# Moving top-k rounds, low parts and local orders in a decoder layer, and transposing x1 before its norm is known

## The chip, the cores and the metric

The kernel runs on 8 cores of one Trainium2 chip. The metric is the device time of one execution in microseconds, that of the slowest core; lower is better. Engines: PE (TensorE matmul), DVE (VectorE), ACT (ScalarE), POOL (GpSimd), SP (SyncE, which issues the DMAs). PSUM is PE's output memory, in eight banks; everything else lives in SBUF.

## The reference

One layer of a decoder, sequence 1024, width 1024, fp32:

```
mod = silu(c) @ ada_w + ada_b           # six rows of 1024: shift, scale, gate, twice
h = rms_norm(x, g0) * (1 + sc_m) + sh_m
proj = h @ w_in                         # q, kv latent, index q/k, z, conv input, dt, gates
y = sigmoid(g_att) * att @ w_o_att + sigmoid(g_ssd) * ssd @ w_o_ssd
    # att: each query keeps the 256 best keys by an index score (top-k), softmax over them
    # ssd: chunked state space model, 4 groups of 8 heads, y * silu(z), normalised by group
x1 = x + gt_m * rms_norm(y @ w_out, g1)
h2 = rms_norm(x1, g2) * (1 + sc_f) + sh_f
out = x1 + gt_f * rms_norm(square(relu(h2 @ w_up)) @ w_down, g3)
```

## The kernel before

Each core makes the 128 output rows of its own tile; what needs all 1024 tokens (the norm of x, its turned copy, the convolution, keys and states) every core does for itself, so there is no traffic between cores. A matmul of full accuracy is three: each operand is split in a high part (a cast to fp32r) and a low part (the rest), and PE multiplies high by high, low by high, high by low.

The work is a list of steps, `ORDER`, written out by hand. Each engine walks the same list and does its share of each step; semaphores tie them together. The steps that matter here:
- `U` 0 to 23: a convolution unit. PE multiplies 128 columns of `w_conv` with h (48 matmuls of 512 columns, for a full unit), ACT takes the first tap from PSUM, DVE the other three (L1453, L1455). Units come in six per group; the unit `6g+1` is short for most of them, since only the core's own 128 tokens are wanted (128x128 pieces). Short ones that matter: 7, 13, 19.
- `T` n: PE transposes unit n; DVE reads it (L1515, L1519, L1521), and PE's next `T` or `U` waits for that read.
- `G1` g, `G2` g: the local part of group g. In `G1` PE makes segment sums from `seg_hi` and `seg_lo`, turns the cross products; ACT copies `cross` (L1193), DVE masks `cb_tri` (L1531).
- `MF` 0 and 1, after U13 and U19: DVE adds up the bias of the second shift and scale (L1550) from bank 5. PE's `G1` 1 and 2 wait for that read (`mod_f_read`), as they write bank 5.
- The top-k of the index score is 64 operations of DVE, 32 times MAX8 and MATCH_REPLACE8 (L1427, L1429), shared out at the end of the steps in `TOPK_STEPS`, 3 or 4 to each.
- `Q`, `Z`, `GS`, `GA`, `OS`, `OA`, `WO`, `UP`, `DN`: products with streamed weights. A weight unit is 512 KB. ACT casts its high part (L1075), DVE subtracts for the low part (L603, `unit_low_part`), in four buffers (`PARTS`), so a step prepares the units four further on, each as PE lets a buffer go (`unit_used`). `next_units(step)` names them. The DMAs run 6 and later 13 units ahead.
- `CKT`, `QT`, `YT`, `TP`, `H2`, `UT`: transposes by PE, read back by DVE or ACT. They take turns in banks 6 and 7 (`turn_banks` waits for the read of the one before).
- `H2`: x1 is normalised, transposed and scaled. DVE writes x1 (L1659), ACT sums its squares (L1288) and takes the root (L1292), DVE makes the reciprocal and a diagonal matrix of it (`diag`, L1666), PE multiplies x1 by `diag` (which turns and scales at once), DVE applies gain and shift (L1616), ACT casts the high part, DVE makes the low part (L1620), and `UP` 0 can start.

In the prologue x is normalised and turned in eight slices; ACT copies slices 1, 2, 5, 6, 7 out of PSUM (L1030), DVE slices 3 and 4 (L1361, L1363), and ACT makes h from them, slice by slice.

Of the kernel before, what the change touches and what calls it, by code (L numbers as in the profile page):

```python
# [12 lines left out]
P = 128  # L13
# [201 lines left out]
def prod_count(use):  # L215
# [5 lines left out]

TOPK_OPS = 2 * (TOPK // 8)
TOPK_STEPS = [s for s in ORDER if s[0] == "U" and 4 <= s[1] < UNITS - 2 and not is_c(s[1])
              or s in (("G2", 0), ("G2", 1), ("G2", 2))]
# [28 lines left out]
def build_program(nc):  # L253
# [56 lines left out]
    diag = place("diag", [P, P], F32, H_AT + 56 * K)[:, :]  # L310
    h2 = place("h2", [P, D], F32, H_AT + 44 * K)
# [120 lines left out]
    with ctx:  # L432
        ps = ctx.enter_context(nc.psum_tensor("ps", [P, 8, 512], F32))

        def sem(name):
# [17 lines left out]
        root_ready, diag_made, xn_turned, xn_by_act, xn_by_dve, h_made, rest_in, mod_ready, small_split_by_dve = (  # L453
            sem(n) for n in ("root_ready", "diag_made", "xn_turned", "xn_by_act", "xn_by_dve", "h_made", "rest_in",
# [26 lines left out]
        unit_used, unit_rounded = sem("unit_used"), sem("unit_rounded")  # L481
# [7 lines left out]
        h2_made, h2_rounded, h2_split, diag_ready = (sem(n) for n in ("h2_made", "h2_rounded", "h2_split", "diag_ready"))  # L489
# [127 lines left out]
        def _(pool):  # L617
# [18 lines left out]
            def seg_low(g):  # L636
# [28 lines left out]
            for step in ORDER:  # L665
# [14 lines left out]
        def _(pe):  # L680
# [54 lines left out]
            for k in range(4, KT):  # L735
                pe.wait_ge(*((xn_by_act, 1), (xn_by_act, 2), (xn_by_dve, 1), (h_made, 1))[k - 4])
# [46 lines left out]
            for step in ORDER:  # L783
# [232 lines left out]
        def _(act):  # L1016
# [27 lines left out]
            xn_copy(2)  # L1044
            h_slice(0)
# [33 lines left out]
            for k in (5, 6, 7):  # L1079
                xn_copy(k)  # L1080
# [65 lines left out]
            for step in ORDER:  # L1146
# [41 lines left out]
                elif kind == "G1":  # L1188
# [3 lines left out]
                    act.wait_ge(cb_out, i + 1)  # L1192
# [8 lines left out]
                elif kind in ("Q", "Z", "GA", "GS"):  # L1201
                    units_high(step, 1)
# [45 lines left out]
                elif kind == "QT":  # L1248
                    act.wait_ge(turned, turned_to(step))
                    nc.scalar.copy(q_t[:, :], two(6)).then_inc(turn_read, 1)  # L1250
                    units_high(("Z", 1), 2)
# [42 lines left out]
                elif kind == "H2":  # L1294
                    units_high(step, 1)
# [498 lines left out]
```

## Time and profile before

| | before |
|---|---|
| median of 3 runs | 673.94 us (673.22 to 674.9) |
| profiled execution, its time | 674.79 us |
| its span, slowest core (6) | 673.0 us |
| spans of cores 0 to 7 | 667.1, 669.2, 671.5, 667.7, 664.7, 671.1, 673.0, 668.4 |
| PE busy on core 6 | 633.8 us (94%) |
| DVE, ACT, POOL busy | 514.7 (76%), 387.0 (58%), 144.7 us (22%) |
| mean granted TensorE clock, cores | 0.985 to 0.997 of full speed |

Rows of the trace are of core 6 if they name no other. A row of a timeline gives the start in us, the length, the engine, the line and its operands; the brackets give how long the engine had been idle, and what ended that.

### The profile page before, as it was taken

What the parts mean: (1) busy time and instruction counts of PE and PEld (TensorE: products, weight loads), DVE (VectorE), ACT (ScalarE), POOL (GpSimd) and SP (SyncE); (2) the same over time, 40 slices, a digit from 0 to 9 for tenths busy, and PEclk for the clock granted to TensorE, in tenths of its full rate; (3) what the DMA queues carried; (4) which work ended last, traced back from release to release, by engine and by line L of the source; (5) the groups of instructions that cost most, each with busy time, mean ns of one, the idle gap of its engine ahead of it and who ended that gap; (6) DMA issues with size and microseconds to landing.
All of it is one profiled execution on the core that took longest, in us unless ns stands there. A gap on an engine that the chain in (4) does not pass through costs nothing.

```text
span 673.0 us, 8386 instructions; the slowest of 8 cores (664.7 to 673.0 us)
## 1 busy us (share of the span) xinstructions
PE 633.8 (94%) x3146; PEld 521.0 (77%) x3146; DVE 514.7 (76%) x661; ACT 387.0 (58%) x475; POOL 144.7 (22%) x68
## 2 busy tenths in 40 slices
PE   5899899999998999999999999998999998999996
PEld 3888768888866888788878776886888876788885
DVE  1698559488589686877779798688966568999996
ACT  6665454553571445433450769577455667688884
POOL 0002131156644546546510110000010000000000
PEclk9899899999999999999999999999999999999999
DMA  8995130134443225515340499586474499599991
GB/s 237 336 341 183 57 119 8 41 114 157 131 132 114 93 97 186 178 40 168 106 135 1 140 284 332 193 294 194 116 248 163 132 329 351 194 299 341 329 334 73
DMA packets 32738, 123.20 MB, mean 183 GB/s; under 512 B 3637, under 2 KB 4149, under 8 KB 31418
## 3 DMA queue, kind: packets, MB, share of 16 engines
q1 hardware_dynamic: 32698, 122.67, 55.5%
q8 instruction: 25, 0.41, 0.3%
q14 instruction: 15, 0.12, 0.1%
HBM read 122.13 MB, written 0.52 MB: 182 GB/s over the span
## 4 chain that ended last, share of the span: by engine, by line
PE 66%; DVE 19%; ACT 6%; issue 4%; DMA 3%; POOL 2%; SPq 1%; DVEq 0%; ACTq 0%; POOLq 0%
PE ps L682 63%; DMA x_tm<-x_rows 2%; DVE conv L1453 2%; DVE top L1427 2%; DVE ada L1338 2%; DVE score L1429 2%; DVE part_lo L603 2%; PE ps L846 1%; POOL ada_sum L634 1%; DVE h_parts L1376 1%; DVE low_extra L603 1%; ACT part_hi L1075 1%; DVE conv L1455 1%; PE ps L930 1%; ACT conv L1159 1%
## 5 line engine op out<-in xcount | busy, mean ns | idle before, releaser
L682 PE MATMUL ps<-h_parts,xw_hi 128*128 128x512 f32 (+1 forms) x704 | 187.8, 388 | 1.9 <-DVE dt L1417 1.9
L1075 ACT CAST part_hi<-ring 128x1024 fp32r<-128x1024 f32 x136 | 140.6, 1050 | 30.6 <-PE ps L682 29.5
L682 PEld LDWEIGHTS ps<-h_parts,xw_hi 128*128 128x128 f32 x704 | 130.2, 191 | 26.3 <-issue 2.1
L682 PE MATMUL ps<-h_parts,xw_lo 128*128 128x512 f32 (+1 forms) x352 | 109.1, 384 | 0.0
L1453 DVE SCALAR_TENSOR_TENSOR conv<-ps,vec_sb,conv 128x1023 f32<-128x1023 f32 (+2 forms) x48 | 54.0, 1126 | 56.4 <-ACT conv L1159 55.6
L603 DVE TENSOR_TENSOR part_lo<-ring,part_hi 128x1024 fp32r<-128x1024 f32 x68 | 83.4, 1252 | 12.0 <-ACT part_hi L1075 11.0
L623 POOL TENSOR_TENSOR xw_lo<-xw_raw,xw_hi 128x1024 fp32r<-128x1024 f32 x24 | 57.4, 2394 | 149.4 <-ACT xw_hi L1059 149.4
L603 DVE TENSOR_TENSOR low_extra<-ring,part_hi 128x1024 fp32r<-128x1024 f32 x67 | 81.2, 1244 | 6.1 <-ACT part_hi L1075 5.4
L634 POOL TENSOR_TENSOR ada_sum<-ada_sum,ada_in_t 128x1024 f32<-128x1024 f32 x28 | 67.3, 2404 | 56.0 <-ACT ada_in_t L1065 54.6
L682 PEld LDWEIGHTS ps<-h_parts,xw_lo 128*128 128x128 f32 x352 | 67.4, 191 | 13.2
L1159 ACT ACTIVATE conv<-ps,vec_sb 128x1024 f32<-128x1024 f32 (+1 forms) x24 | 23.6, 984 | 60.4 <-PE ps L682 60.4
L1134 ACT ACTIVATE conv<-conv,vec_sb 128x1024 f32<-128x1024 f32 x16 | 18.4, 1152 | 44.1 <-DVE conv L1455 44.1
L1427 DVE MAX8 top<-score 128x8 f32<-128x1024 f32 x32 | 39.2, 1225 | 0.8
L1429 DVE MATCH_REPLACE8 score<-top,score 128x1024 f32<-128x1024 f32 x32 | 38.7, 1209 | 0.0
L682 PE MATMUL ps<-small_hi,h_parts 128*128 128x360 f32 x128 | 33.4, 334 | 3.2 <-DVE h_parts L1378 3.2
L1065 ACT ACTIVATE ada_in_t<-ada_in_t,c_act 128x1024 f32<-128x1024 f32 x28 | 31.0, 1141 | 6.5 <-DMA ada_in_t<-ada_rest 6.5
L682 PE MATMUL ps<-part_hi,own_hi 128*128 128x512 f32 x80 | 32.2, 402 | 1.6 <-DVE low_extra L603 1.3
L682 PE MATMUL ps<-part_hi,own_lo 128*128 128x512 f32 x80 | 31.2, 390 | 0.0
L1059 ACT CAST xw_hi<-xw_raw 128x1024 fp32r<-128x1024 f32 x24 | 24.9, 1040 | 10.0 <-PE ps L682 10.0
L1455 DVE SCALAR_TENSOR_TENSOR conv<-ps,vec_sb,conv 128x1021 f32<-128x1021 f32 (+1 forms) x24 | 27.0, 1126 | 0.9
L675 POOL TENSOR_TENSOR y_t_lo<-y_tm,y_t_hi 128x512 fp32r<-128x512 f32 x4 | 5.7, 1413 | 102.0 <-ACT y_t_hi L1229 102.0
L682 PE MATMUL ps<-part_hi,h_t_hi 128*128 128x512 f32 x64 | 25.3, 395 | 1.6 <-DVE h_t_lo L1620 1.6
(284 smaller groups left out, 1242.5 us busy)
## 6 DMA issues: line engine op xcount, KB each, us to landing
ring<-w_units SPq DMA_DIRECT2D x140, 512.0 KB, 7.1
ada_in_t<-ada_rest SPq DMA_DIRECT2D x32, 512.0 KB, 3.7
xw_raw<-w_conv SPq DMA_DIRECT2D x24, 512.0 KB, 4.6
ada<-ada SPq DMA_DIRECT2D x8, 1024.0 KB, 26.3
x_tm<-x_rows SPq DMA_DIRECT2D x8, 512.0 KB, 10.8
small_raw<-w_small SPq DMA_DIRECT2D x2, 720.0 KB, 20.8
w_uk_sb<-w_uk_t SPq DMA_DIRECT2D x1, 1024.0 KB, 10.0
w_uv_sb<-w_uv_r SPq DMA_DIRECT2D x1, 1024.0 KB, 8.8
```

Of the source, the lines that this page charges most:

```text
L603: engine.tensor_tensor(part_lo[s][:, :, :], ring_of(n)[:, :, :], part_hi[s][:, :, :].bitcast(F32), ALU.subtract).then_inc(unit_low[low_sid ...
L623: nc.gpsimd.tensor_tensor(xw_lo[s][:, :, :], xw_raw[s][:, :, :], xw_hi[s][:, :, :].bitcast(F32), ALU.subtract).then_inc(xw_split, 1)
L634: nc.gpsimd.tensor_tensor(ada_sum[b][:, :], ada_sum[b][:, :], ada_in_t[i % 2][:, :], ALU.add).then_inc(ada_added, 1)
L682: return nc.tensor.matmul(o, a, b, start=start, stop=stop)
L1059: nc.scalar.copy(xw_hi[u % 2][:, :, :], xw_raw[u % 2][:, :, :]).then_inc(xw_rounded, 1)
L1065: nc.scalar.activation(t if k else ada_sum[b][:, :], t, ACT.Copy, scale=c_act[:, k:k + 1]).then_inc(ada_scaled, 1)
L1075: nc.scalar.copy(part_hi[n % PARTS][:, :, :], ring_of(n)[:, :, :]).then_inc(unit_rounded, 1)
L1159: nc.scalar.activation(o, src, ACT.Copy, scale=vec[:, V_CW + TAPS * i + TAPS - 1:V_CW + TAPS * (i + 1)]).then_inc(tap_done, 1)
L1427: ve.max(top8[:, :], score[:, :]).then_inc(topk_step, 1)
L1429: ve.match_replace(score[:, :], top8[:, :], score[:, :], TAKEN).then_inc(topk_step, 1)
L1453: V.link(ve.scalar_tensor_tensor(o, src, w, o, ALU.mult, ALU.add))
L1455: ve.scalar_tensor_tensor(o, src, w, o, ALU.mult, ALU.add).then_inc(conv_done, 1)
```

## The change

- Prologue: ACT copies slices 3 and 4 as well.
- Top-k: the shares that stood at `G2` 0, 1 and 2 stand at units 7, 13 and 19, again 3 or 4 operations to each step.
- `G1`: ACT copies `cross` without waiting for DVE's `cb_tri`; DVE waits for ACT's copy instead, and `CKT` 1 waits for the last `cb_tri`.
- `seg_lo` of group 3 is made by DVE after its product at `Z` 0, not by POOL after `Q` 1.
- `Z` 1: ACT casts two high parts before `QT`'s copy and two after it (before: three and one). `OS` 0 and 1: DVE makes two low parts before `YT` 2 and 3 and two after (before: all four).
- `H2`: PE transposes x1 as soon as it is written, without `diag`; one matmul of ones by `diag` spreads the reciprocal roots over all partitions; DVE copies them (`root_row`) and scales by them; ACT adds the shift and casts, in 128x128 pieces, as does DVE for the low parts. The high parts of units 78 and 79 are cast by POOL, their low parts stand before and after the `H2` work, and `H2` 1 follows `H2` 0 directly.

```diff
+HIGH_BY_POOL = [n + PARTS for n in WEIGHT_UNITS["WO", 3]]
...
-TOPK_STEPS = [s for s in ORDER if s[0] == "U" and 4 <= s[1] < UNITS - 2 and not is_c(s[1])
-              or s in (("G2", 0), ("G2", 1), ("G2", 2))]
+TOPK_STEPS = [s for s in ORDER if s[0] == "U" and 4 <= s[1] < UNITS - 2]
...
@@ POOL @@
-                if step == ("Q", 1):
-                    pool.wait_ge(unit_used, last_unit(step))
-                    seg_low(NG - 1)
+                    if step == ("H2", 0):
+                        pool.wait_ge(unit_in[UNIT_SLOT[n]], 16 * arrivals(n))
+                        pool.wait_ge(unit_used, n - PARTS + 1)
+                        nc.gpsimd.tensor_copy(part_hi[n % PARTS][:, :, :], ring_of(n)[:, :, :]).then_inc(rounded_by_pool, 1)
...
@@ PE, CKT @@
+                    if i == 1:
+                        pe.wait_ge(cb_out, NG)
...
@@ PE, H2 @@
-                        pe.wait_ge(diag_ready, 1)
                         turn_banks(step)
+                    pe.wait_ge(x1_ready, i + 1)
                     for k in range(4):
-                        ins = mm(ps[:, 6 + i, k * P:(k + 1) * P], x1[:, (4 * i + k) * P:(4 * i + k + 1) * P], diag, start=True, stop=True)
+                        ins = nc.tensor.transpose(ps[:, 6 + i, k * P:(k + 1) * P], x1[:, (4 * i + k) * P:(4 * i + k + 1) * P], ident)
                     ins.then_inc(turned, 1)
+                    if i == 1:
+                        pe.wait_ge(diag_ready, 1)
+                        mm(ps[:, ROOT_BANK, 0:P], ones, diag, start=True, stop=True).then_inc(roots_spread, 1)
...
@@ ACT, G1 @@
-                    act.wait_ge(cb_out, i + 1)
...
@@ ACT, Z 1 and QT @@
+                        for n in next_units(step)[:2]:
+                            unit_high(n)
...
-                    units_high(("Z", 1), 2)
+                    for n in next_units(("Z", 1))[2:]:
+                        unit_high(n)
...
@@ ACT, H2 @@
-                    units_high(step, 1)
-                    units_high(step, 2)
-                    for j in (2 * i, 2 * i + 1):
-                        act.wait_ge(h2_made, 2 * j + 2)
-                        nc.scalar.copy(flat(h2_t[0][:, 2 * j:2 * j + 2, :]), h2[:, j * 2 * P:(j + 1) * 2 * P]).then_inc(h2_rounded, 1)
+                    for k in range(4 * i, 4 * i + 4):
+                        act.wait_ge(h2_made, k + 1)
+                        nc.scalar.activation(h2_t[0][:, k, :], h2[:, k * P:(k + 1) * P], ACT.Identity, bias=mod[:, k:k + 1]).then_inc(h2_rounded, 1)
...
@@ DVE @@
-                    low_parts(step, slice(0, 2) if kind == "GA" else slice(0, 4))
+                    low_parts(step, slice(0, 2) if kind == "GA" or step in (("OS", 0), ("OS", 1)) else slice(0, 4))
...
@@ DVE, G1 @@
-                    dve.wait_ge(turned, turned_to(step))
+                    dve.wait_ge(turn_read, TURN[step] + 1)
...
@@ DVE, x1 (between the variance and the root) @@
+                        low_parts(("H2", 0), slice(0, 1))
...
@@ DVE, after H2 1 @@
+                    low_parts(("H2", 0), slice(1, 2))
```

At the end of unit 13 DVE's program changes as follows. The rows are those of DVE from the read of the turned unit (`xw_tok`) over the short unit's taps (128x128) to the next unit; `mod` is the read of `MF` 0. Before:

```order
L1515 TENSOR_TENSOR xw_tok<-ps,w_dt 128x7x128
L1519 TENSOR_TENSOR xdt<-ps,dt 128x128
L1521 TENSOR_TENSOR xs_own<-ps,rows_sb 128x128
L1453 SCALAR_TENSOR_TENSOR conv_111<-ps,vec_sb,conv_111 128x128 x2
L1455 SCALAR_TENSOR_TENSOR conv_111<-ps,vec_sb,conv_111 128x128
L1550 TENSOR_TENSOR mod<-ps,vec_sb 128x8
L1453 SCALAR_TENSOR_TENSOR conv_110<-ps,vec_sb,conv_110 128x1023
```

Of the change, the same place:

```order
L1533 TENSOR_TENSOR xs_own<-ps,rows_sb 128x128
L1465 SCALAR_TENSOR_TENSOR conv_112<-ps,vec_sb,conv_112 128x128 x2
L1467 SCALAR_TENSOR_TENSOR conv_112<-ps,vec_sb,conv_112 128x128
L1439 MAX top_185<-score 128x8
L1441 MATCH_REPLACE score<-top_185,score 128x1024
L1439 MAX top_185<-score 128x8
L1562 TENSOR_TENSOR mod<-ps,vec_sb 128x8
L1465 SCALAR_TENSOR_TENSOR conv_111<-ps,vec_sb,conv_111 128x1023
```

Three top-k operations now stand before the read of `MF` 0.

After `G2` 0, on DVE as well (`seg_hi` is the last thing it does there, `xw_tok` to `xs_own` the read that PE's next step waits for). Before:

```order
L1544 TENSOR_TENSOR y_tm<-y_tm,xs_own 128x512
L1420 TENSOR_TENSOR seg_hi<-consts_sb,dta_own_hi 128x1024
L1429 MATCH_REPLACE score<-top_184,score 128x1024
L1427 MAX top_184<-score 128x8
L1429 MATCH_REPLACE score<-top_184,score 128x1024
L1427 MAX top_184<-score 128x8
L1515 TENSOR_TENSOR xw_tok<-ps,w_dt 128x7x128
```

Of the change:

```order
L1556 TENSOR_TENSOR y_tm<-y_tm,xs_own 128x512
L1432 TENSOR_TENSOR seg_hi<-consts_sb,dta_own_hi 128x1024
L1527 TENSOR_TENSOR xw_tok<-ps,w_dt 128x7x128
L1531 TENSOR_TENSOR xdt<-ps,dt 128x128
L1533 TENSOR_TENSOR xs_own<-ps,rows_sb 128x128
```

The four top-k operations between `seg_hi` and the read are gone.

At x1 and `H2`, DVE again (`h_74` is h2, `h_t_lo` its low part, `part_lo` and `low_extra` low parts of weight units). Before:

```order
L1663 TENSOR_SCALAR stat<-stat 128x1
L1665 RECIPROCAL stat<-stat 128x1
L1666 TENSOR_SCALAR diag<-consts_sb,stat 128x128
L1616 TENSOR_SCALAR h_74<-ps,gain,mod 128x128 x4
L1620 TENSOR_TENSOR h_t_lo<-h_74,h_t_hi 128x256 x2
L603 TENSOR_TENSOR part_lo_108<-ring_194,part_hi_106 128x1024
L603 TENSOR_TENSOR part_lo_109<-ring_77,part_hi_107 128x1024
L1616 TENSOR_SCALAR h_74<-ps,gain,mod 128x128 x4
L1620 TENSOR_TENSOR h_t_lo<-h_74,h_t_hi 128x256 x2
```

Of the change:

```order
L1696 TENSOR_SCALAR stat<-stat 128x1
L613 TENSOR_TENSOR part_lo_109<-ring_195,part_hi_107 128x1024
L1699 RECIPROCAL stat<-stat 128x1
L1700 TENSOR_SCALAR diag<-consts_sb,stat 128x128
L1650 COPY root_row<-ps 128x128
L1636 SCALAR_TENSOR_TENSOR h_75<-ps,gain,root_row 128x128 x4
L1643 SCALAR_TENSOR_TENSOR h_t_lo<-h_75,mod,h_t_hi 128x128 x4
L1636 SCALAR_TENSOR_TENSOR h_75<-ps,gain,root_row 128x128 x4
L1643 SCALAR_TENSOR_TENSOR h_t_lo<-h_75,mod,h_t_hi 128x128 x4
L613 TENSOR_TENSOR part_lo_110<-ring_78,part_hi_108 128x1024
```

One low part moved ahead of the reciprocal, the other behind all of `H2`, and the copy of the roots is new.

## Rows read from the trace of the kernel before

**Rows 1.** The waits of PE: total, times, longest (us):

```profile
PE ps L846 <- DVE xs_own L1521: 3.9, 3, 2.8
...
PE ps L930 <- DVE y_tm L1588: 1.8, 1, 1.8
...
PE ps L682 <- ACT cross L1193: 1.4, 1, 1.4
PE ps L682 <- ACT q_t L1250: 1.4, 1, 1.4
PE ps L682 <- DVE low_extra L603: 1.3, 2, 1.0
```

**Rows 2.** PE's timeline: start, length, work, and the idle time before:

```profile
214.92 1.24 PE L846 MATMUL ps<-consts_sb,conv 128*128 128x128 f32 x8 [2.79 <-DVE xs_own L1521]
...
256.85 0.39 PE L682 MATMUL ps<-seg_hi,strict_r 128*128 128x512 f32 x1
...
365.75 1.06 PE L846 MATMUL ps<-consts_sb,conv 128*128 128x128 f32 x8 [0.50 <-DVE xs_own L1521]
...
574.41 0.47 PE L682 MATMUL ps<-part_hi,h_t_hi 128*128 128x512 f32 x1 [0.19 <-DVE h_t_lo L1620]
...
581.69 0.39 PE L682 MATMUL ps<-part_hi,h_t_hi 128*128 128x512 f32 x1
```

**Rows 3.** DVE's timeline before the wait at 214.92:

```profile
199.17 1.22 DVE L1427 MAX8 top<-score 128x8 f32<-128x1024 f32 x1
...
205.05 3.30 DVE L1420 TENSOR_TENSOR seg_hi<-consts_sb,dta_own_hi 128x1024 fp32r<-128x1024 f32 x1
...
208.34 1.20 DVE L1429 MATCH_REPLACE8 score<-top,score 128x1024 f32<-128x1024 f32 x1
...
214.49 0.28 DVE L1521 TENSOR_TENSOR xs_own<-ps,rows_sb 128x128 f32<-128x128 f32 x1
```

**Rows 4.** Two windows of one us; the number after POOL is the granted clock:

```profile
216.00:217.00 1.00, 1.00 (x4) 0.81 (x4) 1.00 (x1) 0.00 (x0) 0.65 (x1) 0.50 0.00 0
571.00:572.00 1.00, 1.00 (x7) 1.00 (x6) 0.00 (x0) 0.84 (x1) 0.00 (x0) 0.50 0.93 381
```

**Rows 5.** The page's costliest groups, a low part and a top-k operation:

```profile
L603 DVE TENSOR_TENSOR part_lo<-ring,part_hi 128x1024 fp32r<-128x1024 f32 x68 | 83.4, 1252 | 12.0 <-ACT part_hi L1075 11.0
...
L1427 DVE MAX8 top<-score 128x8 f32<-128x1024 f32 x32 | 39.2, 1225 | 0.8
```

**Rows 6.** DVE's timeline at the first read of modulation sums:

```profile
253.79 0.15 DVE L1550 TENSOR_TENSOR mod<-ps,vec_sb 128x8 f32<-128x8 f32 x1
```

**Rows 7.** Core 4, DVE's timeline at the second such read:

```profile
321.41 0.16 DVE L1550 TENSOR_TENSOR mod<-ps,vec_sb 128x8 f32<-128x8 f32 x1
```

**Rows 8.** Core 4, PE's timeline at the third G1:

```profile
324.48 0.39 PE L682 MATMUL ps<-seg_hi,strict_r 128*128 128x512 f32 x1
```

**Rows 9.** POOL's timeline beside rows 3:

```profile
198.16 2.37 POOL L623 TENSOR_TENSOR xw_lo<-xw_raw,xw_hi 128x1024 fp32r<-128x1024 f32 x1
...
204.59 2.67 POOL L634 TENSOR_TENSOR ada_sum<-ada_sum,ada_in_t 128x1024 f32<-128x1024 f32 x1 [0.64 <-ACT ada_in_t L1065]
```

**Rows 10.** DVE's timeline at Z0 and at x1:

```profile
389.82 4.05 DVE L603 TENSOR_TENSOR low_extra<-ring,part_hi 128x1024 fp32r<-128x1024 f32 x2
...
570.00 0.16 DVE L1665 RECIPROCAL stat<-stat 128x1 f32<-128x1 f32 x1 [0.83 <-ACT stat L1292]
570.19 0.29 DVE L1666 TENSOR_SCALAR diag<-consts_sb,stat 128x128 f32<-128x128 f32 x1
```

**Rows 11.** ACT's timeline in the prologue and at Z1:

```profile
27.53 1.05 ACT L1041 CAST h_parts<-x_tm 128x1024 fp32r<-128x1024 f32 x1
...
403.34 2.95 ACT L1075 CAST part_hi<-ring 128x1024 fp32r<-128x1024 f32 x3 [0.17 <-PE ps L682]
```

**Rows 12.** POOL's groups: the cast of a slice:

```profile
L661 POOL CAST own_hi<-h_parts 128x1024 fp32r<-128x1024 f32 x1 | 1.0, 1036 | 0.0
```

**Rows 13.** DVE's groups with their shapes, a product of a 128x128 piece:

```profile
L1453 DVE SCALAR_TENSOR_TENSOR conv<-ps,vec_sb,conv 128x128 f32<-128x128 f32 x8 | 2.8, 348 | 1.9 <-ACT conv L1159 1.7
```

More of the change, by code:

```diff
@@ L310, in build_program @@
     diag = place("diag", [P, P], F32, H_AT + 56 * K)[:, :]
+    root_row = place("root_row", [P, P], F32, H_AT + 57 * K)
     h2 = place("h2", [P, D], F32, H_AT + 44 * K)
@@ L597, in unit_low_part @@
         def unit_low_part(engine, queue, n):
-            queue.wait_ge(unit_rounded, n - FIRST_SPLIT + 1)
+            if n in HIGH_BY_POOL:
+                queue.wait_ge(rounded_by_pool, HIGH_BY_POOL.index(n) + 1)
+            else:
+                queue.wait_ge(unit_rounded, n - FIRST_SPLIT + 1 - sum(m < n for m in HIGH_BY_POOL))
             if n >= FIRST_SPLIT + PARTS:
@@ L981, in _ @@
                     if i == 0:
+                        turn_banks(step)
+                    pe.wait_ge(x1_ready, i + 1)
+                    for k in range(4):
+                        ins = nc.tensor.transpose(ps[:, 6 + i, k * P:(k + 1) * P], x1[:, (4 * i + k) * P:(4 * i + k + 1) * P], ident)
+                    ins.then_inc(turned, 1)
+                    if i == 1:
                         pe.wait_ge(diag_ready, 1)
-                        turn_banks(step)
-                    for k in range(4):
-                        ins = mm(ps[:, 6 + i, k * P:(k + 1) * P], x1[:, (4 * i + k) * P:(4 * i + k + 1) * P], diag, start=True, stop=True)
-                    ins.then_inc(turned, 1)
+                        mm(ps[:, ROOT_BANK, 0:P], ones, diag, start=True, stop=True).then_inc(roots_spread, 1)
                 elif kind == "UP":
@@ L1044, in _ @@
             xn_copy(2)
+            xn_copy(3)
             h_slice(0)
@@ L1078, in _ @@
             small_high(0)
-            for k in (5, 6, 7):
+            for k in (4, 5, 6, 7):
                 xn_copy(k)
@@ L1201, in _ @@
                 elif kind in ("Q", "Z", "GA", "GS"):
-                    units_high(step, 1)
+                    if step != ("Z", 1):
+                        units_high(step, 1)
+                    else:
+                        for n in next_units(step)[:2]:
+                            unit_high(n)
                     act.wait_ge(unit_used, last_unit(step))
@@ L1359, in _ @@
             make_gain(0)
-            dve.wait_ge(xn_turned, 1)
-            ve.tensor_copy(xn(3), tiles_of(two(2 * XN_BANK[3]))).then_inc(xn_by_dve, 1)
-            dve.wait_ge(xn_turned, 2)
-            ve.tensor_copy(xn(4), tiles_of(two(2 * XN_BANK[4]))).then_inc(xn_by_dve, 1)
             def small_low(j):
@@ L1671, in _ @@
                     ve.tensor_tensor(u, u, u, ALU.mult).then_inc(u_ready, 1)
-                if kind in ("OA", "H2") and step != ("OA", 3):
+                if kind == "OA" and i != 3:
                     low_parts(step)
+                if step == ("H2", 1):
+                    low_parts(("H2", 0), slice(1, 2))
                 if step == ("MT", 0):
@@ L1689, in _ @@
                         ve.tensor_tensor(ckv_lo[:, c, :], ckv[:, c, :], ckv_hi[:, c, :].bitcast(F32), ALU.subtract).then_inc(ckv_split, 1)
-                if step in (("YT", 0), ("YT", 1)):
-                    low_parts(("GA", i), slice(2, 4))
+                if kind == "YT":
+                    low_parts((("GA", "OS")[i // 2], i % 2), slice(2, 4))
             s, r = stat[:, S_O + 2:S_O + 3], stat[:, S_OR:S_OR + 1]
```

52 lines of the change are left out of this document (33 added, 19 removed).

## The prediction

> **What bounds the kernel now.** I read the page's table of busy times first: PE works 633.8 us of a 673.0 us span (94%), DVE 76%, ACT 58%, POOL 22%. PE is the bound, and this change takes no large work from it, so only three things count: how long PE stands idle, at what clock it runs, and which new waits it gets. The waits of PE [rows 1] name the five places that the change touches: `xs_own` 3.9 us in three waits (the longest 2.8), `y_tm` 1.8, `cross` 1.4, `q_t` 1.4, `low_extra` 1.3. PE's timeline [rows 2] dates them. Next I read the engine that PE waits for at each place, to see what stood in front of the work wanted, and last the clock in windows of 1 us. The granted clock falls to 0.50, which is 1.2 GHz in place of 2.4 GHz, at 216 and at 571 us [rows 4], both times after PE had stood idle for more than 2.5 us. Such a stretch is some 3.4 us long here, so it costs about 1.7 us.
>
> **The change part by part** (core 6, signs as seen by PE's end).
>
> *Prologue: 0.* DVE's two copies only filled its wait for ACT's cast of the first slice of h, which begins at 27.53 and takes 1.05 [rows 11]; ACT was idle before and has room for one copy more. If it had none, a copy of the cast's length would show: 0 to +1.0. I take 0.
>
> *Top-k away from G2.* `T` 9 on PE waits until DVE has read what `T` 8 turned. DVE was late: after `seg_hi` it ran four top-k operations from 208.34 on, and only then the read that ends at 214.77 (214.49 and 0.28) [rows 3]. PE began again at 214.92 after 2.79 idle [rows 2]. Four operations of about 1.22 [rows 5] are 4.9, more than the wait, so it goes, even with the one operation more that unit 9 now carries ahead of this place: −2.79. The half clock right behind it [rows 4] has its cause removed: −1.70 (0 if another idle stretch brings it back). At 365.75 the same reader costs 0.50 [rows 2]: −0.50. What is late next there is PE itself.
>
> *Top-k behind the short units.* At unit 13 three operations now stand before DVE's read of `mod`, and PE's `G1` waits for this read. Before, the read began at 253.79 [rows 6] and PE's segment sums at 256.85 [rows 2]: 3.06 of margin. Three operations are 1.22 x 3 and a small load, 3.7; with the read's own 0.15 and the signal (0.05) this is 3.93, so PE stops for 0.87. At unit 19 core 4, which has no half clock there, has 321.41 [rows 7] against 324.48 [rows 8], a margin of 3.07; two of its three operations are MATCH_REPLACE8 with its load, 3.8, so 0.93. Together +1.80. Behind DVE's read also stand the taps of the next unit, but these have PE's whole next unit to be ready in. Bounds: 0 if DVE comes to the short unit 0.9 earlier, now that it is not held up at G2, and +4.3 if the one operation more that some steps ahead carry comes on top at both (2 x 1.25). I take +1.80, as DVE here waits for ACT's tap and PE's product, not for its own work.
>
> *G1's order.* ACT's copy of `cross` no longer waits for DVE. PE waited 1.4 us for it [rows 1]. −1.41; bounds 0 (if the copy has been waiting for PE's transposes) and −1.8 with the smaller waits of the other groups.
>
> *`seg_lo` from POOL to DVE.* At 389.82 two low parts took DVE 4.05 [rows 10], where two of 1.25 are 2.5 [rows 5]: POOL had its 2 us product of two SBUF operands at the same time. PE's wait for `low_extra` was 1.0 [rows 1]. It goes: −1.01. DVE now does this product itself, about 1.25, behind its work for `Z` 0, where it waits for ACT anyhow; without this cover it would cost that 1.25.
>
> *Z 1.* ACT cast three high parts in 2.95 [rows 11] before it copied the turned q, and PE waited 1.4 for the copy [rows 1]. One cast less, 1.0, goes ahead; −1.05, with 0 and −1.4 as bounds. The cast left over is needed only some units later.
>
> *OS.* Before `y_tm` for `YT` 3 DVE makes four low parts (4 x 1.25 = 5.0, [rows 5]), now two, 2.5. The wait of 1.8 [rows 1] goes: −1.76. The two behind are wanted four units later; DVE is 76% busy, and I see nothing behind them that was already late. Bound: −1.0 if the softmax operation behind them comes later by one low part.
>
> *H2.* This needs a count. Before: `diag` is ready at 570.48 (570.19 and 0.29) [rows 10], `UP` 0 starts at 574.41 with one wait inside, and ends as the next step starts at 581.69 [rows 2], 11.2 after `diag`. After the change: a low part of 1.25 [rows 5] stands where DVE had 0.83 idle before the reciprocal at 570.00 [rows 10]: +0.4. Then a matmul of 128 columns with its signal, which no row shows alone (between 0.13, an eighth of the 1.06 of eight such transposes, and 0.47, the first 512 columns at 574.41 [rows 2]): 0.35. A copy of a 128x128 piece, by the read at 214.49 0.28 [rows 3]. Eight scalings at 0.35, the price of the same operation on the same shape [rows 13]: 2.8. Eight low parts of 128x128 at 0.28 to 0.35: 2.5. The last weight unit's low part 1.25. Signals 0.3. That is 7.9, when the last unit's data are there; the unit itself is a quarter of 24 matmuls at 0.23, 1.4. So `UP` 0 ends 9.3 after the old `diag`: −1.9. Against this stand two things. POOL casts two slices, 1.04 each [rows 12], close to DVE's chain to x1. A DVE operation with two SBUF operands waits here for POOL's: at 205.05 it took 3.30 instead of 1.25 beside a POOL operation that began at 204.59 and took 2.67 [rows 3, 9]. From 0 to 2.1; I take 0.6, since the first cast falls on low parts before x1 and only the second can touch the chain. And the half clock at 571 [rows 4] lay on transposes and a wait; with less idle work there it may reach into `UP` 0: 0 to 1.7, I take 0.8. Net −0.5, from −1.9 to +1.9.
>
> The Trainium skill (SBUF — State Buffer, Who interferes with whom) says that a VectorE instruction with two SBUF inputs contends with a GpSimd instruction that reads SBUF, and that whoever issues first holds the shared pair for its whole length. The trace agrees (3.30 instead of 1.25). By this rule both POOL casts could hold up DVE's path to x1, and the `H2` term would be +1.0 instead of −0.5.
>
> **The sum:** −1.41 −2.79 −1.70 −0.50 +1.80 −1.01 −1.05 −1.76 −0.50 = −8.9. From the profiled execution's 674.79 this is 665.9; the median shown lies 0.85 below that execution (673.94), so 665.0.
>
> **The rivals.**
> 1. *H2 gives nothing or loses.* Both casts hold up DVE, or the half clock falls into `UP` 0 in full: the term is 0 to +1.9, so 665.5 to 667.5, about 667. For it: rows 3 and 9; and all cores but one have a half clock near 571, so the clock may not go away with a shorter pause. Against it: POOL is otherwise idle there, and the second cast needs only be done before the new chain asks for it. 0.17.
> 2. *The half clock of 216 comes elsewhere.* The new stops at `G1` 1 and 2 are 0.9 each and the 1.7 stays: 666.7 to 668.4. For it: the clock at 216 followed a stop. Against: the stops of 1.8 at `y_tm` and 1.4 at `q_t` [rows 1] have no half clock behind them. 0.12.
> 3. *The change does not do what it says at G2.* After the top-k is gone, `seg_hi` on DVE, stretched to 3.30 by POOL [rows 3, 9], is what the next read waits for; and the low parts moved behind `YT` are late at the next step. Half of the 5.0 of G2 and of the 1.76 is lost: about 668.5. Against it: `seg_hi` was done at 208.34, more than 5 us before the read. 0.07.
> 4. *More is won than the sum.* DVE reaches the short units earlier, so the 1.80 is not paid, and the smaller waits of `G1` in other groups go: below 662. 0.07.
> 5. *Slower.* POOL has operations of 2.4 us next to the short units. If a top-k operation waited for POOL's as `seg_hi` did, three would take up to 3 x 2.4 more, so the read of `mod` comes 7 us late, each time with a half clock: 2 x (7.2 + 1.7) less what they overlap, about +15, so 680. The point from which it decides: the two stops at `G1` together over 10.7 us (1.8 and the 8.9 gained). Against it: MAX8 at 199.17 took its usual 1.22 while POOL ran from 198.16 for 2.37 [rows 3, 9]. 0.02.
>
> **How the numbers follow.** The forecast as summed has 0.55; the rivals 0.17, 0.12, 0.07, 0.07 and 0.02. The likeliest is 665.0. The range of 8 in 10 takes the forecast and most of rivals 1 and 2, with half the `G1` order's and the prologue's bounds: 662.0 to 668.8. About 0.3% is what a measurement of this kernel can tell from no change, that is 2.0 us. Every case but the last and the joint occurrence of rivals 1 to 3 lies more than 2.0 below 673.94: faster 0.95, within 0.3% 0.03, slower 0.02.
>
> **What would show each step.** PE's waits should no longer have `xs_own` at the step after `G2` 0, nor a clock of 0.50 there; `cross`, `low_extra` and `y_tm` should be gone and `q_t` down to some 0.3. Two new stops under 1 us, released by DVE's read of `mod`, should stand before the segment sums of `G1` 1 and 2. `UP` 0 should start some 3.3 us after the old place of `diag`, and end 9.3 to 10.7 after it. I would be wrong if a stop at the segment sums exceeds 2 us, if DVE's rows with two SBUF operands between POOL's two casts are stretched, if the half clock is found at another place at equal length, or if the stops named go but PE meets its next wait a few matmuls later, so that its idle total falls by less than 7 us.

## Result and the profile after the change

The changed kernel takes 666.4 us where the kernel before takes 673.8: ratio 0.9888, 95% interval 0.9864 to 0.9912. The forecast was 665.0, and the result lies in its range of 662.0 to 668.8. The profiled execution is of 666.44 us, its cores between 661.1 and 664.7. Core 6 went from 673.0 to 662.5. The mean over the eight cores fell by 5.7 only, from 669.1 to 663.4: the metric is the slowest core, and core 6 had two half-clock stretches before (near 24 and near 318) that the others had not.

The waits of PE in the changed kernel, core 6 (total, times, longest), answer to [rows 1]:

```profile
PE ps L974 <- DVE p_t_lo L1629: 2.8, 3, 1.1
PE ps L691 <- DVE h_t_lo L1643: 2.3, 1, 2.3
...
PE ps L691 <- DVE mod L1562: 1.9, 2, 1.0
...
PE ps L691 <- DVE diag L1700: 1.2, 1, 1.2
...
PE ps L691 <- ACT q_t L1267: 0.3, 1, 0.3
```

`y_tm` and `cross` are gone on this core (on core 1 PE still waits 0.9 for `cross`), `xs_own` is down from 3.9 to two waits of 0.6 and 0.4, `q_t` from 1.4 to 0.3. `mod` is new, twice just under 1.0. `p_t_lo` was 1.7 in two waits and is 2.8 in three; that was not forecast. All in all PE stood idle for 34.7 us on core 6, where it had been 39.2 (span less busy time): 4.5 less. The prediction had named a fall of less than 7 as a sign that PE meets its next wait further on; the rows of the table below show where it does.

PE's timeline of the changed kernel, core 6, at `T` 9 and at `G1` 1, answers to [rows 2]:

```profile
208.04 1.04 PE L855 MATMUL ps<-consts_sb,conv 128*128 128x128 f32 x8
...
249.38 0.47 PE L691 MATMUL ps<-seg_hi,strict_r 128*128 128x512 f32 x1 [0.93 <-DVE mod L1562]
```

The idle 2.79 is gone, and the new stop is 0.93 where 0.87 was forecast. DVE's rows just ahead of it, changed kernel, core 6, show why [rows 6]:

```profile
245.25 1.22 DVE L1439 MAX8 top<-score 128x8 f32<-128x1024 f32 x1
246.51 0.09 DVE L1441 MATCH_VALUE_LOAD score<-top,score 128x8 f32 x1
246.59 1.21 DVE L1441 MATCH_REPLACE8 score<-top,score 128x1024 f32<-128x1024 f32 x1
247.83 1.23 DVE L1439 MAX8 top<-score 128x8 f32<-128x1024 f32 x1
248.97 0.15 DVE L1562 TENSOR_TENSOR mod<-ps,vec_sb 128x8 f32<-128x8 f32 x1
```

At H2, PE's rows of the changed kernel, core 6, show three pauses:

```profile
557.42 1.23 PE L996 MATMUL ps<-consts_sb,x 128*128 128x128 f32 x8 [0.75 <-DVE x L1692]
559.82 0.49 PE L691 MATMUL ps<-diag,consts_sb 128*128 128x128 f32 x2 [1.17 <-DVE diag L1700]
562.61 0.77 PE L691 MATMUL ps<-part_hi,h_t_hi 128*128 128x512 f32 x1 [2.31 <-DVE h_t_lo L1643]
```

The changed kernel's windows of 1 us there (core 6; the number after POOL's is the granted clock) answer to the second row of [rows 4]:

```profile
563.00:564.00 1.00, 1.00 (x3) 0.74 (x3) 1.00 (x5) 0.66 (x3) 0.00 (x0) 0.50 0.33 131
566.00:567.00 1.00, 1.00 (x3) 0.73 (x3) 0.73 (x2) 0.65 (x1) 0.00 (x0) 0.50 0.00 0
568.00:569.00 1.00, 1.00 (x5) 0.81 (x4) 0.00 (x0) 0.84 (x1) 0.00 (x0) 0.70 0.94 340
```

and the kernel before, core 6, in windows at the same work:

```profile
574.00:575.00 1.00, 0.81 (x5) 0.54 (x4) 0.86 (x3) 0.37 (x1) 0.00 (x0) 0.96 0.00 0
576.00:577.00 1.00, 1.00 (x6) 0.81 (x5) 1.00 (x1) 0.00 (x0) 0.00 (x0) 1.00 0.08 29
```

Before, `UP` 0 ran at full clock on core 6. Now its matmuls stand at 1.2 GHz from 562.61 to 568.7; the stretch is 6.8 us long instead of 3.4. This is not the same on every core: before, it was 3.4 us on five cores, 6.8 on cores 1 and 2 and absent on core 7; with the change it is 6.8 on seven cores and 3.4 on core 4.

To see where the time went, I took the start of the first matmul of each step and the lengths between, as means over eight cores. `KQ` is the first index score, `CB3` the cross products of `G1` 3, `TP` and `YT` the transposes of prob and y, `GR2` the last gate matmuls before x1, `UT0` the transposes behind `UP` 1. b1, n4 and n5 are experiments below.

```
                 before   change   difference    b1      n4      n5
start -> KQ       97.74    98.61      +0.87     98.82   99.15   98.89
G1_0 -> G2_0      15.25    13.72      -1.53     14.13   13.91   14.00
T8 -> T9          14.73    11.81      -2.92     11.81   11.81   11.81
T9 -> T10         13.01    11.77      -1.24     11.77   11.77   11.77
T10 -> G1_1       28.50    29.57      +1.07     29.58   28.50   28.49
T15 -> G1_2       40.57    41.53      +0.96     41.52   40.37   40.38
Q0 -> T23         19.78    18.51      -1.27     19.78   18.51   18.52
T23 -> QT          6.34     7.28      +0.94      6.33    7.51    6.50
QT -> CB3          3.41     2.29      -1.12      3.52    2.38    2.79
CB3 -> TP3        81.05    79.11      -1.94     81.23   76.59   76.60
TP3 -> YT3         6.38     7.59      +1.21      6.38    6.34    6.35
GR2 -> UP0         8.23     7.86      -0.37      8.51    8.91    7.82
UP0 -> UT0        12.82    13.28      +0.46     12.84   11.10   10.99
```

What is left out falls by 0.85 in all (0.65 of it at the last group's `T` 21). Seven of the thirteen lengths repeat to 0.1 over the cores of a kernel wherever no half clock falls into them, so a part of 0.5 us can be read there from one profile, which the total, uncertain by 0.25%, can't show. The other six (`start`, `G1_0`, `T23` to `QT`, `QT` to `CB3` and the two at H2) differ more from core to core, the start by 3 us, and a difference of 0.3 in their means says little. In a slower state cores run at a granted clock of 0.81 for long stretches: two of the changed kernel's four executions did (677.4 and 678.8; 666.4 is that of the other two), single ones elsewhere, and all of u1 to u5 and n1 (u4 and u5 only behind `UP` 0), so these six have no totals, and for u1, u2, u3 and n1 the lengths used are those of cores 0 to 3.

### The profile page after: what moved, and what is told of

It reads as the page before. It is cut to its first block, busy times and chain, and to the rows that moved or that the text cites. A ratio compares the mean times of both kernels' runs of the same rounds, so it can differ in the third digit from the quotient of the medians.

```text
span 664.7 us, 8381 instructions; the slowest of 8 cores (661.1 to 664.7 us)
## 1 busy us (share of the span) xinstructions
PE 629.1 (95%) x3140; PEld 517.0 (78%) x3140; DVE 513.0 (77%) x665; ACT 387.5 (58%) x479; POOL 147.1 (22%) x69
## 4 chain that ended last, share of the span: by engine, by line
PE 65%; DVE 20%; ACT 6%; DMA 4%; issue 4%; POOL 1%; SPq 1%; DVEq 0%; ACTq 0%; POOLq 0%
PE ps L691 62%; DVE ada L1354 3%; DMA x_tm<-x_rows 2%; DVE part_lo L613 2%; DVE conv L1465 2%; PE ps L855 2%; DVE score L1441 1%; DVE h_parts L1388 1%; DVE top L1439 1%; DMA ring<-w_units 1%; DVE conv L1467 1%; DVE low_extra L613 1%; DMA ada_in_t<-ada_rest 1%; ACT part_hi L1089 1%; POOL ada_sum L644 1%
## 5 line engine op out<-in xcount | busy, mean ns | idle before, releaser
L691 PE MATMUL ps<-h_parts,xw_hi 128*128 128x512 f32 (+1 forms) x704 | 185.9, 385 | 1.9 <-DVE dt L1429 1.9
L1089 ACT CAST part_hi<-ring 128x1024 fp32r<-128x1024 f32 x134 | 138.8, 1052 | 30.4 <-PE ps L691 28.6
L613 DVE TENSOR_TENSOR part_lo<-ring,part_hi 128x1024 fp32r<-128x1024 f32 x68 | 85.6, 1283 | 11.7 <-ACT part_hi L1089 10.5
L613 DVE TENSOR_TENSOR low_extra<-ring,part_hi 128x1024 fp32r<-128x1024 f32 x67 | 79.5, 1217 | 5.9 <-ACT part_hi L1089 5.1
L1439 DVE MAX8 top<-score 128x8 f32<-128x1024 f32 x32 | 39.2, 1225 | 0.8
```

Of the source, the lines that this page charges most:

```text
L613: engine.tensor_tensor(part_lo[s][:, :, :], ring_of(n)[:, :, :], part_hi[s][:, :, :].bitcast(F32), ALU.subtract).then_inc(unit_low[low_sid ...
L691: return nc.tensor.matmul(o, a, b, start=start, stop=stop)
L1089: nc.scalar.copy(part_hi[n % PARTS][:, :, :], ring_of(n)[:, :, :]).then_inc(unit_rounded, 1)
L1439: ve.max(top8[:, :], score[:, :]).then_inc(topk_step, 1)
```

## Experiments

Ratios are to the kernel before on the same chip. All edits are to the changed kernel, but for b1.

**u1: top-k back.**

```diff
-TOPK_STEPS = [s for s in ORDER if s[0] == "U" and 4 <= s[1] < UNITS - 2]
+TOPK_STEPS = [s for s in ORDER if s[0] == "U" and 4 <= s[1] < UNITS - 2 and not is_c(s[1])
+              or s in (("G2", 0), ("G2", 1), ("G2", 2))]
```

> The changed kernel with only the top-k shares put back behind G2 0, 1 and 2. Theory A (each wait is a term of its own): PE's stop of 2.9 us at T 9 comes back with a half-clock stretch worth 1.65 behind it, and 0.6 in the last group; in exchange the two stops before the segment sums of G1 1 and 2 (0.92 and 0.96) go. Net +3 us against the changed kernel, some 669.5. Rival B (the shift of work between steps only trades one wait for another of equal size): within 1 us of the changed kernel, 665.5 to 667.5.

`T` 8 to 9 took 14.74, 13.68, 12.68 and 14.84 (11.81 with the change), and half clock came behind it only on core 3 (13.35 to `T` 10; the others 11.83). Both stops at `mod` went (28.5; 40.4). From `KQ` to `Q` 0 the four cores changed by +2.4, -0.9, +0.8 and +4.3; 0.7 of the last two lies ahead of `G1` 0, where these cores ran at 0.81, and without it the mean is +1.3. So the direction is A's, but not the size: the wait came back in full on two of the four cores, and the half clock behind it is not on every core, as it was not before (six of eight).

**b1: the kernel before, with top-k alone moved.** The same two lines, the other way.

> The kernel before with only the top-k shares moved as in the change. Theory A (the terms measured between the two traces are this edit's own): T 8 to T 9 takes 2.9 less, T 9 to T 10 1.6 less on the cores that had half clock there, the last group 0.6 less, the stops at G1 1 and 2 cost 1.07 and 1.15: -2.9, some 671. Rival B (part of the T 9 term needs the new order of G1 as well, since both wait for DVE around G2 0): under -1.5.

Ratio 0.9936 (0.9917 to 0.9956), -4.3 us. The table's rows from `T8` to `G1_2` are all reproduced. The verdict is A's: more than the forecast -2.9. Besides, `G1_0` to `G2_0` fell from 15.25 to 14.13, which I had put down to the order of `G1`.

**u4: G1's order back.**

```diff
+                    act.wait_ge(cb_out, i + 1)
                     nc.scalar.copy(flat(cross[:, :, :]), two(6)[:, 0:OWN0]).then_inc(turn_read, 1)
...
-                    dve.wait_ge(turn_read, TURN[step] + 1)
+                    dve.wait_ge(turned, turned_to(step))
...
@@ PE, CKT @@
-                    if i == 1:
-                        pe.wait_ge(cb_out, NG)
```

> The changed kernel with ACT's copy of cross waiting for DVE's cb_tri again. Theory A: from the first index scores to G2 0 it takes 0.8 to 2.7 more, by core, as before, so +1.0 to +1.6. Rival B (DVE, relieved of top-k elsewhere, has cb_tri ready in time): under +0.3.

`G1_0` to `G2_0` took 13.61, 15.10, 13.58, 14.18, 13.94, 13.59, 13.59 and 14.39: 14.0 in the mean, against 13.7, so +0.3 and nearer to rival B. With b1 this says that the moved top-k alone brings 1.1 of the 1.5. That the order brings the rest is not shown: kernels that keep the new order have 13.8 (n2, n3), 13.9 (n4) and 14.0 (n5) as well, and PE still waits 1.2 for `cross` on core 0 of n2.

**n1: modulation read first.**

```diff
-TOPK_STEPS = [s for s in ORDER if s[0] == "U" and 4 <= s[1] < UNITS - 2]
+TOPK_STEPS = [s for s in ORDER if s[0] == "U" and 4 <= s[1] < UNITS - 2 and s[1] not in (13, 19) or s[0] == "MF"]
```

> The changed kernel with the top-k shares of units 13 and 19 moved behind the read of the modulation sums (MF 0 and 1). Theory A: the two stops of 0.92 and 0.96 before the segment sums go, with some 0.2 more around them: -2.0, some 664.4. Rival B (DVE is behind at these places in any order, so the three top-k operations make the next unit's taps late instead): PE stops at the next T or at G2 instead, and the sum is within 0.7 of the changed kernel.

`T10` to `G1_1` and `T15` to `G1_2` were 28.5 and 40.4 on each of the four cores, as before the change, and up to `Q` 0 the mean gain was 2.3. Nothing came back: A holds.

**u2: low parts of OS ahead of YT again.**

```diff
-                    low_parts(step, slice(0, 2) if kind == "GA" or step in (("OS", 0), ("OS", 1)) else slice(0, 4))
+                    low_parts(step, slice(0, 2) if kind == "GA" else slice(0, 4))
...
-                if kind == "YT":
-                    low_parts((("GA", "OS")[i // 2], i % 2), slice(2, 4))
+                if step in (("YT", 0), ("YT", 1)):
+                    low_parts(("GA", i), slice(2, 4))
```

> The changed kernel with all four low parts of OS 0 and 1 ahead of YT 2 and 3 again. In the changed kernel the wait of 1.9 for y_tm went, but PE waits 1.2 one transpose later, and DVE's two low parts behind YT 2 take 3.44 instead of 2.35 while POOL makes its low part of y. Theory A (the two low parts are held by POOL there): with the four low parts ahead, they take 4.7 together, PE waits 1.9 again and not the 1.2; +0.7, some 667.1. Rival B (DVE has simply too much work between two transposes of prob, wherever the low parts stand): PE's waits in this stretch stay within 0.2 of the present 1.2, 666.4.

PE's wait for `y_tm` was back (1.8), `YT2` to `YT3` took 11.53 (10.81 with the change, 11.52 before) on all four cores: +0.72, and the two low parts took 2.35 here (u2, DVE on core 1):

```profile
479.70 2.35 DVE L613 TENSOR_TENSOR part_lo<-ring,part_hi 128x1024 fp32r<-128x1024 f32 x2
```

The changed kernel has, DVE on core 6:

```profile
475.54 0.69 DVE L1607 TENSOR_TENSOR y_tm<-ps,vec_sb 128x512 f32<-128x512 f32 x1
476.14 3.44 DVE L613 TENSOR_TENSOR part_lo<-ring,part_hi 128x1024 fp32r<-128x1024 f32 x2
```

and POOL beside it:

```profile
476.96 1.54 POOL L684 TENSOR_TENSOR y_t_lo<-y_tm,y_t_hi 128x512 fp32r<-128x512 f32 x1 [12.98 <-ACT y_t_hi L1246]
```

The reader sees 1.1 us more for the same two operations, beside a POOL operation that begins 0.8 later. Of the 1.2 us that PE waits one transpose later, 1.1 is thus the hold; this is worked out from the rows, as no run keeps the two low parts there and moves POOL's operation. The Trainium skill (SBUF — State Buffer, Who interferes with whom) has this as a rule: VectorE with two SBUF inputs against GpSimd reading SBUF. The trace agrees (3.44 for 2.35).

**n2: the same low parts in the exponential's pause.**

```diff
-                if kind == "YT":
-                    low_parts((("GA", "OS")[i // 2], i % 2), slice(2, 4))
+                if kind == "YT" and i < 2:
+                    low_parts(("GA", i), slice(2, 4))
...
                                             op0=ALU.add, op1=ALU.min, accum_out=st[:, 0:1]).then_inc(s_read, 1)
+                    if 4 <= i <= 5:
+                        low_parts((("GA", "OS")[(i - 2) // 2], (i - 2) % 2), slice(2, 4))
                     dve.wait_ge(exp_done, i + 1)
```

> The changed kernel, with the two low parts that stand behind YT 2 (and YT 3) moved into the pause in which DVE waits for ACT's exponential of the next head (1.31 us idle). Theory A (the two are held by POOL's low part of y for 1.1 us, and the pause is unused): they take 2.4 instead of 3.44, PE's wait of 1.2 for the low part of the turned prob goes, -1.2. Rival B (DVE's work between two transposes is too long in any order): the wait stays within 0.3 of 1.2.

`TP3` to `YT3` fell to 6.35 on all cores, -1.24. DVE's rows of n2, core 6:

```profile
480.85 1.23 DVE L1592 CUSTOM_DVE_ANT_0 prob<-ps,score 128x1024 f32<-128x1024 f32 x1 [0.71 <-PE ps L691]
482.00 0.08 DVE L1592 DVE_READ_ACCUMULATOR2_ANT att_stat<- 128x1 f32 x1
482.00 2.38 DVE L613 TENSOR_TENSOR part_lo<-ring,part_hi 128x1024 fp32r<-128x1024 f32 x2
```

and POOL's beside them:

```profile
480.86 1.30 POOL L684 TENSOR_TENSOR y_t_lo<-y_tm,y_t_hi 128x512 fp32r<-128x512 f32 x1 [12.98 <-ACT y_t_hi L1246]
```

POOL now runs beside `prob`, one input of which is in PSUM, and neither is held: POOL took 1.30, `prob` its 1.23. The edit takes away both the hold and the low parts themselves, so it shows that the wait hangs on them (theory A's place and size), not the share of each. The kernel's total did not show it: ratio 0.9883 (0.9852 to 0.9914), 667.5 us, the same as the changed kernel again on this chip (667.5; 0.9900, 0.9863 to 0.9937). Its `KQ` was 1.4 later in the profile.

The changed kernel again, which the last comparison uses:

> The changed kernel once more, on the chip of the next three, so that they have it beside them. Expected: 1.1% below the kernel before on the same chip, and stage by stage within 0.2 us of its first profile wherever the clock is the same.

**u3: x1 and H2 as before.** The edit takes back all H2 lines of the diff.

> The changed kernel with x1 and H2 as before (x1 times diag, four 128-wide pieces with gain and shift, high parts by ACT). Theory A (the H2 edit shortened the chain by 2 us and lost this again to a half-clock stretch of 7 us instead of 3.4): from the last gate matmuls to the first UT PE takes within 0.5 us of the changed kernel, 666 to 667, and the stretch at half clock is some 3.4 us with almost none of it on UP 0. Rival B (the chain itself is no shorter, as the 128x128 pieces cost what they save): UP 0 starts at the same time after x1 as in the changed kernel, and the clock does not matter.

`GR2` to `UT0` took 21.86, 21.84 and 21.21 on cores 1 to 3 (21.48 on core 0), against 20.4 to 21.6 in the changed kernel and 20.6 to 21.5 before. So the two forms of H2 take the same time as far as this run can tell, as theory A has it, but the clock was 0.81 close by, and the run settles little; UP 0 did start later, 8.1 to 8.8 behind `GR2` instead of 7.8. The test of the cause is the next one.

**n3: matmuls in PE's pauses at H2.**

```diff
+                        for _ in range(4):
+                            mm(ps[:, ROOT_BANK, 0:256], ones, consts[:, 0:256], start=True, stop=True)
                         pe.wait_ge(diag_ready, 1)
                         mm(ps[:, ROOT_BANK, 0:P], ones, diag, start=True, stop=True).then_inc(roots_spread, 1)
+                        for _ in range(8):
+                            mm(ps[:, prod_bank(("WO", 0)), 0:256], ones, consts[:, 0:256], start=True, stop=True)
```

> The changed kernel, with matmuls whose results nobody reads in PE's two pauses at H2: 4 of 256 columns after the transposes of x1, 8 after the matmul that spreads the roots. Theory A (the H2 edit does shorten the chain, but PE's pauses of 0.75, 1.17 and 2.31 us bring half clock for 7 us, of which UP 0 bears all): the clock stays at 1.00, from UP 0's start to the first UT takes 11.3 us instead of 12.6 to 13.8, and the kernel gains 1.3 to 2.5. Rival B (half clock there comes from something else than the pauses): no change in the clock, and UP 0 starts later by what the added matmuls overrun, 0 to 0.5.

Windows of n3, core 1 (clock 1.00 in each us of the stretch):

```profile
564.00:565.00 1.00, 1.00 (x6) 0.89 (x5) 1.00 (x5) 0.95 (x4) 0.00 (x0) 1.00 0.96 336
567.00:568.00 1.00, 1.00 (x6) 0.83 (x5) 1.00 (x5) 0.55 (x2) 0.00 (x0) 1.00 0.33 135
```

PE's timeline of n3, core 1:

```profile
561.12 1.89 PE L691 MATMUL ps<-consts_sb 128*128 128x256 f32 x8
562.85 0.38 PE L691 MATMUL ps<-diag,consts_sb 128*128 128x128 f32 x2
563.07 3.62 PE L691 MATMUL ps<-consts_sb 128*128 128x256 f32 x16
566.34 0.58 PE L691 MATMUL ps<-part_hi,h_t_hi 128*128 128x512 f32 x1
```

`UP0` to `UT0` took 11.10 to 11.12 on all eight cores, where it takes 12.6 to 13.8 in the two profiles of the changed kernel. So the pauses do bring the half clock, and A holds. `UP` 0 itself began 1.08 later, since each added matmul takes two records of 0.22 to 0.24 and I had sized it as one; the net gain was 1.0 (`GR2` to `UT0` 20.0 against 21.0). Ratio 0.9880 (0.9854 to 0.9906), which can't be told from the changed kernel's 0.9900; the gain is read from the lengths alone.

**n4: n1, n3 and n2 (for GA too) in one.**

> Three of these edits in one: top-k of units 13 and 19 behind the modulation read (2.2 us less up to the products with streamed weights, on each of four cores measured), low parts in the exponential's pause for GA 0 and 1 as well as OS 0 and 1 (1.2 for OS, up to 1.7 for GA where PE waits 0.62 and 1.10), and the added matmuls at H2 (1.3 to 2.5). If the terms add, 6 us below the changed kernel, some 660.5; if the waits only move, 663 to 665.

661.8 us, ratio 0.9799 (0.9770 to 0.9828). The terms add: on every core 1.08 and 1.15 at `mod` with 0.2 behind them, 2.5 in GA, 1.25 in OS, 1.0 at H2, 7.2 in all. From this go 0.8 by which `start` to `KQ` was longer than in the second profile of the changed kernel and 0.25 at `G1_0`; that makes 6.15, the difference of the mean spans (663.2 and 657.0). Between the two medians it is 5.7.

**u5: seg_lo back to POOL.**

```diff
@@ DVE, Z 0: the wait for the others and the product into seg_lo[1] go @@
-                        dve.wait_ge(x_done, UNITS)
-                        dve.wait_ge(seg_low_ready, NG - 1)
...
@@ POOL @@
+                if step == ("Q", 1):
+                    pool.wait_ge(unit_used, last_unit(step))
+                    seg_low(NG - 1)
```

> The changed kernel with seg_lo of group 3 made by POOL after Q 1 again, and Z 1's split of casts kept. In the changed kernel Q 0 to T 23 is 1.27 shorter than before, but T 23 to QT 0.5 to 2.1 longer, by core. Theory A (DVE's 1.22 for seg_lo stands before its read of T 23, behind casts by ACT that wait for the DMAs of the weight units): T 23 to QT falls by up to 1.2 towards 6.4 to 7.2, while Q 0 to T 23 takes 1.0 to 1.3 more; the sum within 0.5 of the changed kernel. Rival B (the whole lengthening is late DMAs, and the place of seg_lo is without effect): T 23 to QT stays, and the kernel is 1.2 longer.

`Q0` to `T23` went back to 19.78, `T23` to `QT` to 6.33 on seven cores, and `Q0` to `CB3` took 28.7 in the mean, against 28.1 and 28.5 in the two profiles of the changed kernel: theory A. So `seg_lo` on DVE is worth 0.2 to 0.6 us, not 1.0. The rows of DVE in the changed kernel's second profile, core 0, show the order:

```profile
395.74 1.22 DVE L1575 TENSOR_TENSOR seg_lo<-consts_sb,dta_own_lo 128x1024 fp32r<-128x1024 f32 x1
396.87 1.08 DVE L1527 TENSOR_TENSOR xw_tok<-ps,w_dt 128x896 f32<-128x896 f32 x1
```

and PE, same profile and core, waits for the end of that read:

```profile
398.41 1.09 PE L914 MATMUL ps<-consts_sb,q_tm 128*128 128x128 f32 x8 [1.47 <-DVE xs_own L1533]
```

DVE's low parts ahead of it wait for ACT's casts, and ACT there waits for weight units still on their way. This is likely why the read is late by a different amount on each core, but no run separates it. In the kernel before the longest of these waits was 0.5 on any core; ACT's rows of the changed kernel's second profile, core 0, have:

```profile
389.61 1.05 ACT L1089 CAST part_hi<-ring 128x1024 fp32r<-128x1024 f32 x1 [1.13 <-DMA ring<-w_units]
391.48 1.05 ACT L1089 CAST part_hi<-ring 128x1024 fp32r<-128x1024 f32 x1 [0.83 <-DMA ring<-w_units]
```

**n5: n4, seg_lo behind DVE's read of T 23, and 3 and 5 added matmuls.**

```diff
@@ DVE, gone from Z 0 and put behind the reads of the last T @@
+                if step == ("T", UNITS - 1):
+
+                    dve.wait_ge(x_done, UNITS)
+                    dve.wait_ge(seg_low_ready, NG - 1)
...
@@ PE, H2 @@
+                        for _ in range(3):
...
+                        for _ in range(5):
```

> The three edits of the best kernel so far, and two more: seg_lo of group 3 on DVE behind its read of T 23 instead of ahead of it, and fewer added matmuls at H2 (3 and 5 instead of 4 and 8), since with 4 and 8 UP 0 started 1.08 later than without. Theory A: UP 0 starts as early as in the changed kernel with the clock at 1.00, -1.0 against the best kernel, and T 23 to QT is 0.5 to 1.2 shorter: 660 to 660.5. Rival B (late DMAs fill the gap at QT; the shorter filling lets the clock fall again): within 0.5 of 661.8.

`GR2` to `UP0` is 7.82 and `UP0` to `UT0` 10.99: 18.8 together, 2.2 below the kernel before and 2.3 below the changed one. `T23` to `QT` fell to 6.50 (mean), of which `QT` to `CB3` took 0.4 back. 661.2 us, ratio 0.9790 (0.9771 to 0.9808). The profile shows spans 1.9 below n4's (655.1 against 657.0, mean of cores); the totals, 661.2 and 661.8, can't tell the two apart.

## Why the prediction was right, and which of its terms were not

- *Top-k away from G2: right.* -2.92 at `T` 9 on all cores (forecast 2.79), the half clock behind it gone where it had been (1.65, forecast 1.70), -0.65 in the last group (0.50).
- *The new stops at G1 1 and 2: right, a little small.* 1.07 and 1.16 for 0.87 and 0.93 (the second without core 6, whose half clock near 318 makes the mean 0.96). The 0.2 more is the way from DVE to PE: the first segment sum starts 0.40 to 0.44 after the read of `mod` starts, on every core, where the sum had 0.15 for the read and 0.05 for the signal. POOL's operations of 2.4 us did not hold the top-k operations beside them (1.22, 1.21, 1.23), so the slower rival had no ground.
- *G1's order: right in size, wrong in cause.* `G1_0` to `G2_0` fell by 1.5 (forecast 1.41), but b1 gives 1.1 of this to the moved top-k, and the rest can't be told from the spread of this length. My sum took DVE's lateness at `cb_tri` as fixed, while the same change relieved DVE there.
- *`seg_lo` to DVE: the term right, its cover wrong.* -1.27 came at `T` 23 for the forecast 1.01. That the 1.22 on DVE is hidden was wrong: it stands ahead of the read of `T` 23, and PE waits 0.5 to 1.8 longer for that, 0.94 in the mean (1.33 in the second profile). With `Z` 1's 1.12 (forecast 1.05) the two edits bring 1.45 of 2.06 (1.05 in the second profile).
- *OS: the failed term.* -1.76 was forecast, with -1.0 as its bound; -0.72 is what stays. The wait went (1.94), and 1.21 came back one transpose later. The prediction looked for work behind `YT` that was already late, and overlooked that POOL's low part of y starts exactly there; it had priced this hold at other places [rows 3, 9].
- *H2: the chain right, the clock behind it mis-sized.* `UP` 0 started as forecast on core 6 (7.8 behind `GR2`, 0.85 earlier; on four other cores it starts no earlier than before, 7.84 to 7.92), and n5, at full clock, shows the whole stretch 2.2 shorter than before for a forecast chain of -1.9. POOL's casts, priced at 0.6, held nothing: the two took 2.92 together behind DVE's low parts, and DVE's chain to x1 had its usual lengths (changed kernel, core 6):

```profile
552.42 2.35 DVE L613 TENSOR_TENSOR low_extra<-ring,part_hi 128x1024 fp32r<-128x1024 f32 x2
...
553.73 2.92 POOL L680 CAST part_hi<-ring 128x1024 fp32r<-128x1024 f32 x2 [64.41 <-PE ps L691]
```

  The rule of the Trainium skill (SBUF — State Buffer, Who interferes with whom) by which the term would have been +1.0 is not broken here: DVE's two low parts began first, and POOL was the one held. The half clock, priced at 0.8, took 2.7 on core 6 and 1.5 to 2.7 on the others (12.6 to 13.8 against 11.1). Net +0.1 instead of -0.5, in the mean over the cores. This is what rival 1 had as its second condition, half clock in `UP` 0 in full; its 665.5 to 667.5 holds the 666.4 measured.
- *Start: +0.87 in the mean, forecast 0.* b1, whose prologue is that of the kernel before, has +1.08. So it does not come from ACT's copies. The profiles have half-clock stretches near 24, 38 and 72 on other cores each time, but these are not all of it: on cores without any, `KQ` starts at 97.0 before (mean of four), 97.7 in b1 (three) and 97.9 in the second profile of the changed kernel (four). The cause stays open; the kernel before has one profile only.

The sum for core 6 was -8.9, and -8.35 was measured from slowest core to slowest. In the mean over the cores, the lengths measured make -5.7. On core 6 itself the fall was 10.5, but 2.3 of it came ahead of `KQ` (100.03 to 97.71) and 1.6 from the half clock near 318 that did not return, and neither is in the sum: what the sum counts made 6.6 there. So the total fits better than the terms do, and that is luck: core 6 was the slowest before because of half-clock stretches that the change does not touch.

## What to carry to other kernels

Where a wait is removed, ask of each operation put in its place which other engine starts at that very moment, and through which memory it reads: here 1.2 of 1.9 us came back, 1.1 of it so. A chain that is made shorter but full of pauses may cost TensorE its clock on the work behind: here the shorter chain alone won nothing, and with a few matmuls of no use in its pauses 2.2 us. And lengths between steps, over all cores, tell parts of 0.5 us apart where totals don't. A sum for the slowest core should say which of that core's waits the others share.

## What the runs showed of the hardware that I had not expected

- Half clock (1.2 GHz) lasted 6.8 us on seven of eight cores (six in the second profile), else 3.4, behind pauses of 0.75, 1.17 and 2.31 with short work between. Behind one pause of 2.9 with eight matmuls at its end it lasted 3.4 us on five cores, 6.8 on two, and one had none. Filled pauses kept 2.4 GHz on all eight cores, in three kernels.
- The same wait does not always bring it: with 2.9 us idle at `T` 9, half clock followed on six of eight cores before, and in u1, with 0.9 to 3.0 us idle, on one of the four cores read.
- DVE's operations with two SBUF operands waited for POOL's (3.44 for 2.35), those with one operand in PSUM and the top-k ones did not; which of the two engines is held depends on which came first (POOL's two casts took 2.9 instead of 2.1 behind DVE).
